# Attention sums inverted in a dense tile on VectorE and broadcast through memory, with the first pattern's copies on ScalarE

## What was changed

`recip` goes. GpSimd's queue fetches one row of the sums per head into a dense tile `dn` of 128 x 32, VectorE inverts it in one `reciprocal` (slot 6; slot 4 in pass 11), and the queue stores the result to a scratch tensor and loads it back, broadcast over 64 partitions per head, into `rec`, which is now 2048 wide. On GpSimd's queue these transfers stand first in each pass, ahead of the loads of weights. The scalings move from slots 8, 10, ... 22 to slots 16 to 23 (pass 11: from 8 to 15 to 11 to 18; for pass 11's own sums they stand ten MLP steps later than before). The eight copies of the first pattern into `acc` move from VectorE to ScalarE, with a semaphore of their own.

```diff
-    SCALE_AT = {(P, 8 + e if P == 11 else 8 + 2 * e): e for P in range(1, 12) for e in range(8)}
-    RECIP_AT = {(P, k - 1): e for (P, k), e in SCALE_AT.items()}
+    SCALE_AT = {(P, 11 + e if P == 11 else 16 + e): e for P in range(1, 12) for e in range(8)}
+    def rdn_slot(P):
+        return 4 if P == 11 else 6
...
+        def fetch_sums(Q):
+            gp.wait_ge(acc_done, (Q + 1) * 16)
+            gp.dma_start(out=dn[0:64, :], in_=acc[Q % 2][64:65, 0, :].rearrange("o (x j) -> o x j", j=32)).then_inc(dn_in, 16)
+            gp.dma_start(out=dn[64:128, :], in_=acc[Q % 2][0:1, 1, :].rearrange("o (x j) -> o x j", j=32)).then_inc(dn_in, 16)
+        def store_reciprocals(Q):
+            gp.wait_ge(rdn_done, Q + 1)
+            if Q >= 1:
+                gp.wait_ge(attn_done, 8 * Q)
+            gp.dma_start(out=recs[:, :].rearrange("h (x j) -> (h x) j", j=32), in_=rdn[:]).then_inc(recs_out, 16)
+        def broadcast_reciprocals(Q):
+            gp.wait_ge(recs_out, 16 * (Q + 1))
+            for hh in range(2):
+                gp.dma_start(out=rec[64 * hh:64 * hh + 64, :], in_=recs[hh:hh + 1, :].broadcast_to([64, 2048])).then_inc(rec_in, 16)
...
         for P in range(12):
+            if P >= 1:
+                fetch_sums(P - 1)
+                store_reciprocals(P - 1)
+                broadcast_reciprocals(P - 1)
             if P + 2 < 12:
                 load_weights(P + 2)
...
             if U >= 2:
-                pe.wait_ge(acc_done, U - 1)
+                pv_left(pe, U - 2)
...
-        def recip(P, ch, hh):
...
+        def copy_sums(P, u):
+            U = unit_ix(P, 0, u)
+            act.wait_ge(pv_mm, U + 1)
+            if u == 0 and P > 1:
+                act.wait_ge(attn_done, P * 8 - 8)
+            act.copy(out=acc[P % 2][:, :, u * 256:(u + 1) * 256],
+                     in_=ps[:, 4 + U % 2, :].rearrange("p (h n) -> p h n", h=2)).then_inc(copy_done, 1)
...
-            if (P, k) in RECIP_AT:
-                recip(P - 1, RECIP_AT[(P, k)] // 2, RECIP_AT[(P, k)] % 2)
+            if k < 8:
+                copy_sums(P, k)
...
+        def reciprocals(P):
+            v.wait_ge(dn_in, 32 * (P + 1))
+            v.reciprocal(out=rdn[:], in_=dn[:]).then_inc(rdn_done, 1)
...
             if ch == 0 and hh == 0:
+                v.wait_ge(rec_in, 32 * (P + 1))
...
+            if P >= 1 and k == rdn_slot(P):
+                reciprocals(P - 1)
             if (P, k) in SCALE_AT:
                 scale_attn(P - 1, SCALE_AT[(P, k)] // 2, SCALE_AT[(P, k)] % 2)
...
-            accumulate(P, k // 8, k % 8)
+            if k >= 8:
+                accumulate(P, k // 8, k % 8)
```

More of the change, by code:

```diff
@@ L98, in build_program @@
     vs = nc.dram_tensor("vs", [6, 6144, 192], BF16, kind="Internal").ap()
+    recs = nc.dram_tensor("recs", [2, 2048], F32, kind="Internal").ap()
     mixs = nc.dram_tensor("mixs", [8, 128, 8, 512], BF16, kind="Internal").ap()
@@ L136, in build_program @@
     rf = place("rf", [128, 32], F32)
+    dn = place("dn", [128, 32], F32)
+    rdn = place("rdn", [128, 32], F32)
     base1 = top[0]
@@ L161, in build_program @@
     acc = [None, place("acc1", [128, 2, 2048], F32)]
-    rec = place("rec", [128, 512], F32)
-    top[0] += 6144
+    rec = place("rec", [128, 2048], F32)
     base_att = top[0]
@@ L266, in build_program @@
     va_in = [sem("va_in%d" % i) for i in range(3)]
-    lnd_done, rec_done = sem("lnd_done"), sem("rec_done")
+    dn_in, rdn_done, recs_out, rec_in = sem("dn_in"), sem("rdn_done"), sem("recs_out"), sem("rec_in")
     w1s_out = [sem("w1s_out%d" % i) for i in range(8)]
@@ L272, in build_program @@
     fill_mm, pj_done = sem("fill_mm"), sem("pj_done")
-    qk_mm, exp_done, bias_done, pv_mm, acc_done = sem("qk_mm"), sem("exp_done"), sem("bias_done"), sem("pv_mm"), sem("acc_done")
+    qk_mm, exp_done, bias_done, pv_mm, copy_done, acc_done = sem("qk_mm"), sem("exp_done"), sem("bias_done"), sem("pv_mm"), sem("copy_done"), sem("acc_done")
     attn_done = sem("attn_done")
@@ L505, in unit_ix, with pv_left @@
         return P * 24 + pi * 8 + u
+    def pv_left(eng, U):
+        P, n = divmod(U, 24)
+        if n < 8:
+            eng.wait_ge(copy_done, P * 8 + n + 1)
+        else:
+            eng.wait_ge(acc_done, P * 16 + n - 8 + 1)
     units2 = [(h, g) for h in range(2) for g in range(8)]
@@ L829, in pool_program @@
                 square_relu(T, f)
+                if (T, f) == (0, NF + 1):
+                    fetch_sums(11)
+                if (T, f) == (0, NF + 4):
+                    store_reciprocals(11)
+                if (T, f) == (0, NF + 6):
+                    broadcast_reciprocals(11)
             if T + 2 < 8:
@@ L1016, in ff1 @@
                 if f1_bank(f) in (4, 5):
-                    pe.wait_ge(acc_done, 288)
+                    pe.wait_ge(acc_done, 192)
                 else:
@@ L1279, in act_program @@
                 relu(T, f, f1_bank(f))
-                if T == 0 and f < NF + 4:
-                    recip(11, f - NF, 0)
-                    recip(11, f - NF, 1)
             for h in range(2):
@@ L1427, in accumulate @@
             v.wait_ge(pv_mm, U + 1)
[L1428 to L1433, removed]
+            if pi == 1 and u == 0:
+                v.wait_ge(copy_done, P * 8 + 8)
+            if pi == 2 and u == 0:
+                v.wait_ge(acc_done, P * 16 + 8)
             q = 2 * half
[L1435 to L1438, removed]
+            if d == 4:
                 dst = acc[P % 2][:, :, q * 512:(q + 2) * 512].rearrange("p h (c r i) -> p h r c i", r=4, i=8)[:, :, gi, :, :]
@@ L1445, in accumulate @@
                 src = ps[:, 4 + U % 2, :].rearrange("p (q c i) -> p q c i", q=2, i=8)
[L1446 to L1449, removed]
+            v.tensor_tensor(out=dst, in0=dst, in1=src, op=ALU.add).then_inc(acc_done, 1)
+        def reciprocals(P):
+            v.wait_ge(dn_in, 32 * (P + 1))
+            v.reciprocal(out=rdn[:], in_=dn[:]).then_inc(rdn_done, 1)
         def scale_attn(P, ch, hh):
             if ch == 0 and hh == 0:
+                v.wait_ge(rec_in, 32 * (P + 1))
                 if P >= 1:
                     v.wait_ge(att_out, 16 * P)
-            v.wait_ge(rec_done, P * 8 + ch * 2 + hh + 1)
             nps = slice(0, 64) if hh == 0 else slice(64, 128)
             v.tensor_tensor(out=att[nps, ch * 512:(ch + 1) * 512],
-                            in0=acc[P % 2][nps, hh, ch * 512:(ch + 1) * 512], in1=rec[nps, :], op=ALU.mult).then_inc(attn_done, 1)
+                            in0=acc[P % 2][nps, hh, ch * 512:(ch + 1) * 512], in1=rec[nps, ch * 512:(ch + 1) * 512], op=ALU.mult).then_inc(attn_done, 1)
         def add_h2(T, h, blk):
@@ L1523, in dve_program @@
                 scales_at(items)
-                if T == 0 and f < NF + 4:
-                    scale_attn(11, f - NF, 0)
-                    scale_attn(11, f - NF, 1)
+                if T == 0 and f == NF + 3:
+                    reciprocals(11)
+                if T == 0 and NF + 10 <= f < NF + 14:
+                    scale_attn(11, f - NF - 10, 0)
+                    scale_attn(11, f - NF - 10, 1)
                 if T > 0 and f % 2 == 1 and f < 8:
```

## The computation

```python
for window, dilation in DILATED_PATTERNS:          # ((128, 1), (512, 4), (2048, 16))
    o, lse = dilated_window_attention(q, k, v, slopes, window, dilation)
    outs.append(o); lses.append(lse)
w = jax.nn.softmax(jnp.stack(lses, axis=0), axis=0)
return jnp.sum(w[..., None] * jnp.stack(outs, axis=0), axis=0)
```

## The kernel as it stood

| | us |
|---|---|
| median of 3 runs | 1886.66 (1885.31 to 1886.92) |
| the profiled execution | 1901.88 |
| its span on the slowest core | 1900.8 |
| TensorE busy | 1734.6 (91%) |
| ScalarE busy | 883.9 (47%) |
| VectorE busy | 858.1 (45%) |
| GpSimd busy | 425.3 (22%) |

### One profiled run, no edit

How to read it: one execution, slowest core, us unless ns; L and a number is a source line. 1 busy time by engine, 2 the same in 40 slices (tenths; PEclk the granted TensorE clock), 3 DMA queues, 4 the chain that set the end, 5 groups by cost and what they waited for, 6 DMA issues and landing times.

```text
span 1900.8 us, 33596 instructions; the slowest of 8 cores (1873.0 to 1900.8 us)
## 1 busy us (share of the span) xinstructions
PE 1734.6 (91%) x11460; PEld 894.7 (47%) x11460; DVE 858.1 (45%) x1198; ACT 883.9 (47%) x1553; POOL 425.3 (22%) x361
## 2 busy tenths in 40 slices
PE   3988899888888868778999999999999999999997
PEld 1545455555555545444444444444444444444443
DVE  3655563788888887874303114023032131230102
ACT  3745564699999878846303213223033132231221
POOL 2212133000000010103413314234234142241330
PEclk9999999999999999978999999999999999999999
DMA  9688986778666854424264345542642563445433
GB/s 223 182 176 167 197 200 148 180 187 186 150 168 148 196 161 141 153 94 167 100 232 176 130 180 213 198 167 101 233 155 109 202 233 123 176 168 189 133 132 112
DMA packets 142548, 317.74 MB, mean 167 GB/s; under 512 B 71712, under 2 KB 88992, under 8 KB 132528
## 3 DMA queue, kind: packets, MB, share of 16 engines
q1 hardware_dynamic: 135984, 283.54, 44.5%
q0 software_dynamic: 6400, 32.05, 11.8%
HBM read 301.96 MB, written 62.39 MB: 192 GB/s over the span
## 4 chain that ended last, share of the span: by engine, by line
PE 73%; ACT 10%; issue 6%; DMA 5%; DVE 3%; SPq 1%; ACTq 0%; DVEq 0%
PE ps L967 23%; PE ps L1043 23%; PE ps L947 6%; ACT P L1178 5%; PE ps L886 5%; PE ps L928 4%; PE ps L1010 4%; PE ps L991 2%; PE ps L877 2%; DMA vs<-vst 2%; ACT acc L1186 2%; PE ps L861 2%; DMA xt<-x_own 2%; DVE P L1421 1%; DMA xt<-x_halo 1%
## 5 line engine op out<-in xcount | busy, mean ns | idle before, releaser
L967 PE MATMUL ps<-hn2T,W1b 128*128 128x512 bf16 x1984 | 450.5, 385 | 0.0
L1043 PE MATMUL ps<-W2b,aT 128*128 128x512 bf16 x2048 | 443.3, 379 | 0.0
L773 POOL TENSOR_TENSOR aT<-rl 128x512 bf16<-128x512 f32 x256 | 273.7, 1080 | 550.0 <-ACT rl L1226 549.7
L1043 PEld LDWEIGHTS ps<-W2b,aT 128*128 128x128 bf16 x2048 | 200.4, 98 | 241.6
L1178 ACT ACTIVATE P<-ps 128x1024 bf16<-128x1024 f32 x288 | 278.0, 1018 | 68.7 <-PE ps L991 67.7
L967 PEld LDWEIGHTS ps<-hn2T,W1b 128*128 128x128 bf16 x1984 | 195.8, 99 | 239.1 <-issue 33.4
L1226 ACT ACTIVATE rl<-ps 128x512 f32<-128x512 f32 x256 | 151.4, 597 | 290.8 <-PE ps L967 246.0
L1463 DVE TENSOR_TENSOR h<-h,ps 128x512 f32<-128x512 f32 x64 | 43.9, 687 | 509.8 <-PE ps L1043 509.8
L1010 PE MATMUL ps<-P,vaug 128*128 128x128 bf16 (+1 forms) x1920 | 179.1, 233 | 67.9 <-DVE acc L1449 55.3
L1421 DVE TENSOR_TENSOR P<-P,wt 128x1024 bf16<-128x1024 bf16 x288 | 210.1, 734 | 67.0 <-ACT P L1178 64.1
L1232 ACT ACTIVATE junkc<-h 128x512 bf16<-128x512 f32 x64 | 40.3, 630 | 403.4 <-DVE h L1463 396.5
(11 more groups left out here) (92 smaller groups left out, 1451.8 us busy)
## 6 DMA issues: line engine op xcount, KB each, us to landing
W2b<-w2s SPq DMA_DIRECT2D x128, 512.0 KB, 6.5
W1b<-w1s SPq DMA_DIRECT2D x62, 1024.0 KB, 8.6
vaug<-vs SPq DMA_DIRECT2D x12, 1536.0 KB, 13.5
xt<-x_own SPq DMA_DIRECT2D x32, 512.0 KB, 8.8
h<-x_res SPq DMA_DIRECT2D x32, 512.0 KB, 7.4
out<-ot SPq DMA_DIRECT2D x32, 512.0 KB, 6.1
vs<-vst SPq DMA_DIRECT2D x48, 288.0 KB, 7.1
vaug<-vs SPq DMA_DIRECT2D x12, 960.0 KB, 5.2
```

Of the source, the lines that this page charges most:

```text
L773: gp.tensor_tensor(out=aT[:, f, :], in0=rl[n % 2][:], in1=rl[n % 2][:], op=ALU.mult).then_inc(aT_done, 1)
L967: m = pe.matmul(ps[:, bk, :], lhsT=W1b[w1_buf(n)][:, c, cc * 128:(cc + 1) * 128], rhs=hn2T[T % 2][:, c, :], start=c == 0, stop=c == 7)
L1043: m = pe.matmul(ps[:, blk, :], lhsT=aT[:, f, blk * 128:(blk + 1) * 128], rhs=W2b[n % NW2][:, cc, :], start=g == 0 and cc == 0, stop=g == 7 ...
```

## Measured

The kernel now needs 0.65% less time.

The changed kernel takes 0.9935 of the time before, interval 0.991 to 0.9961: 0.65%, or about 12 us, faster. The medians of all 20 runs of each on the same chips, 1884.87 and 1893.88 us, differ by less, because they hold a few runs in which one die had a lower clock and which the ratio leaves out.

What follows compares the result with a forecast made beforehand. ScalarE's reciprocals were taken to set the pace of slots 8 to 23; 2.8 us lost, 2.9 won and nothing won left a few tenths a pair, some 5 us with the last pair: 1881 us, range 1864 to 1910.

Steps and rivals of the forecast that it cites:

- the price of the copies: Slots 0 to 7: ScalarE copies at 0.60 us each make a cycle 3.6 us instead of 2.9, 2.8 us lost.
- Slots 8 to 15: Without reciprocals or scalings they run as slots 0 to 7 did, 2.8 to 2.9 us a cycle: 2.9 us won.
- Slots 16 to 23: VectorE's six operations a cycle follow each other at about 0.6 us, 3.6 to 3.7 us: nothing won.
- The late broadcast: Transfers between slots 6 and 16 make scalings 2 us late in ten pairs, about 1905 us; slower overall had chance 0.32.
- the sum of a few tenths a pass: Attention stage: gains and losses of the three stretches net a few tenths of a microsecond won per head pair.
- The last pass: Last head pair: its lighter ScalarE, with the few tenths per pair, brings some 5 us in all, 0.3%.

Runs made afterwards that it cites:

- The three kernels with the chain of transfers: The changed kernel (0.9935 of before), the changed kernel with its eight copies back on VectorE (0.9925), and the changed kernel with the broadcast cut to a quarter (0.987).
- the three without it: The kernel before (1), before with only the eight copies moved to ScalarE (1.0131), and before with ScalarE's reciprocals left out (0.9703).

## Review

### Why the direction was right and the terms were not

The main cause of the result: before, 16 activations a pass on ScalarE, the reciprocals, set the pace of slots 8 to 23 of every attention pass. With those activations left out of the kernel before, and nothing put in their place, the kernel took 0.9703 of its time and a pass 36.2 us instead of 40.6 at the median. The change removes them too but kept only 0.65% of the 3.0%. The rest went to VectorE's scalings, crowded into slots 16 to 23, to a broadcast that lands late ahead of them, and to ScalarE's copies in slots 0 to 7.

The forecast counted a stretch from the cycle in which VectorE does the work of its first slot. So counted, mean of passes 1 to 7 over all cores, in us:

| | before | forecast | after | reciprocals left out |
|---|---|---|---|---|
| slots 0 to 7 | 11.6 | 2.8 more | 12.0 | 11.3 |
| slots 8 to 15 | 14.7 | 2.9 less | 11.2 | 12.6 |
| slots 16 to 23 | 14.3 | the same | 16.7, of which 1.3 waiting | 12.5 |
| one pass | 40.6 | a few tenths less | 40.0 | 36.5 |

- The step that failed first is the price of the copies: each of the four cycles of slots 0 to 7 was to take 3.6 us instead of 2.9, 2.8 us lost a pass. Only 0.4 was lost. A copy was priced by its duration, 0.60 us, but the next instruction starts 0.47 us after it, so that the two middle cycles took 3.3 us and not 3.6 (2.7 before). The first took about 2.6 (2.9 before), perhaps because ScalarE runs ahead while VectorE is at the crowded scalings, which was not tried by itself. The last took 2.8 (3.25 before, and 4.2 with the copies moved alone): the first reciprocal had stood in slot 7, and the forecast counted all of them to slots 8 to 23. That the copies are a cost and no gain is shown: moved alone they lengthened slots 0 to 7 by 2.2 us and made the kernel before 1.3% slower.
- Slots 8 to 15, without reciprocals and scalings, were to win 2.9 us and won 3.5.
- Slots 16 to 23 were to win nothing, with six VectorE operations a cycle in 3.6 to 3.7 us. The six took 3.84 us, so that these slots lost 1.1 us even without the waits: 15.4 after, 14.3 before.
- The late broadcast stood in the sum at nothing and beside it as the way to slower, 2 us in each of ten passes. It came at half of that size, 9.9 us a core in all, in passes 1 to 8. With the broadcast cut to a quarter the wait was all but gone and the kernel took 0.987 instead of 0.9935, two intervals that overlap; its passes 0 to 10 were 9.6 us shorter.
- That the sum of a few tenths a pass was near is luck: the copies came out 2.4 us better a pass and slots 8 to 15 0.6, the scalings 1.1 worse and the wait 1.3 worse.

The rest of the difference lies in the other passes. These sums are counted from the first `bias` of each pass. Pass 0, which has copies and no reciprocals to lose, lost 1.0 us; passes 1 to 7 won 4.9 in all, and passes 8 to 10 won 10.1 of the 14.0 that passes 0 to 10 won together.

- Passes 8 to 10 hold eight more ScalarE activations of 1.15 us that fold the gains into the output weights. Before, one of them lengthened its cycle by 1.04 us in slots 12 and 20 (4.43 for 3.39 and 4.96 for 3.92, five times) and by 0.5 in slot 4. After, those in slots 12 and 20 cost nothing (2.91 and 3.83 with and without), because ScalarE no longer sets the pace there, and those in slot 4 cost 1.0 (4.32 for 3.30). An estimate from these cycles: 3.7 of the 10.1 us. Most of the rest is what any pass wins when its broadcast is on time, as in passes 9 and 10: about 2 us, 38.7 instead of 40.6.
- The last pass was counted as a gain, for its ScalarE has less to do. From pass 11 to the MLP's step 8 the kernel lost 4.3 us, and won 3.4 from there to step 31. In pass 11 VectorE waited 2.3 to 5.6 us a core for the residual rows; ahead of the same operation before it waited 0.9 to 1.4, for TensorE. That the passes ahead are faster does not explain it: with the reciprocals left out they were 49 us shorter in all, and that wait was 1.3 to 1.4 us, for TensorE. The three kernels with the chain of transfers wait for the rows and the three without it do not; how much of the 4.3 us this makes was not tried. Behind it, MLP steps 20 to 24, where VectorE waits for the last broadcast and scales pass 11's own outputs, took 16.3 us instead of 11.3; with the broadcast cut to a quarter they took 13.7.

So 14.0 us in passes 0 to 10 less 0.9 behind them make 13, beside the 12 us by the runs.

### What to carry to other kernels

Read the limit by stretch and sum over the passes that differ: three of eleven passes gave 10 of the 14 us here. Count the stretches of a forecast and of its check from the same mark; two slots' difference moved a crowded cycle from one stretch into the next. Price an instruction in a queue that never empties by the distance of starts, not by its duration. When work leaves the limiting engine, look at what comes next in each stretch: spreading eight scalings over 16 slots left 25.1 us for these slots, and crowding them into the last eight 26.7, with the late transfers not counted. A chain of three dependent transfers took about 24 us that must fit ahead of its first use.

### What the runs showed of the hardware

An 8 KB fetch of one row of sums landed after 7.4 us at the median (3.5 to 9.4), a 16 KB store after 5.7 and a 512 KB broadcast on the same queue after 6.6. Yet the broadcast cut to 128 KB landed after 3.3. The 512 KB store of `att`, on another queue, landed after 8.9 us before, and after 3.3 when the change had moved its moment. So size alone did not tell the latency; what else did was not tried.

VectorE's multiplication of two SBUF tiles stood still while GpSimd squared a tile. GpSimd and VectorE after, the same stretch:

```profile
719.39 7.05 POOL L796 TENSOR_TENSOR sq<-mixT 128x4096 bf16<-128x4096 bf16 x1
```

```profile
718.40 0.69 DVE L1453 TENSOR_TENSOR P<-P,wt 128x1024 bf16<-128x1024 bf16 x1 [0.25 <-ACT P L1218]
719.32 7.68 DVE L1453 TENSOR_TENSOR P<-P,wt 128x1024 bf16<-128x1024 bf16 x1 [0.22 <-ACT P L1218]
```

One `bias` took 7.68 us instead of 0.69. Before, the same happened in pass 9 with 7.91 us, so it makes little of the difference: the cycles around it were longer by 9.4 us than in other passes before, and by 8.5 after. It moved from the first slots of pass 9 into slots 8 to 15, since the squaring now stands behind the chain on GpSimd's queue. The Trainium skill (SBUF — State Buffer, SBUF: two separate sides) states that VectorE with two SBUF inputs and a reading GpSimd instruction share one pair of ports as an exclusive lock, held for a whole instruction; the trace agrees with its 7.05 us beside 7.68.
